# A macaron decoder layer on eight cores: first modulation rows in 8 KB runs, second tile modulated by VectorE, last block in halves

**Trace summary.** How to read it: one execution, slowest core, us unless ns; L and a number is a source line. 1 busy time by engine, 2 the same in 40 slices (tenths; PEclk the granted TensorE clock), 3 DMA queues, 4 the chain that set the end, 5 groups by cost and what they waited for, 6 DMA issues and landing times.

```text
span 2276.7 us, 30888 instructions; the slowest of 8 cores (2268.8 to 2276.7 us)
## 1 busy us (share of the span) xinstructions
PE 2195.9 (96%) x10900; PEld 1031.6 (45%) x10900; DVE 1316.8 (58%) x2025; ACT 582.8 (26%) x883; POOL 382.9 (17%) x448
## 2 busy tenths in 40 slices
PE   2989999999999999998999999999999999999997
PEld 1434444444444555554444444444444444444443
DVE  4316976767675776546678765545454545454524
ACT  4114111111111111145666671111111111111110
POOL 4003311111111110102443442101010101010101
PEclk8999999999999999999999999999999999999998
DMA  9994433433332434635975567312121212121300
GB/s 246 187 212 137 138 145 95 146 96 136 103 139 84 162 116 134 156 94 142 240 187 167 147 155 176 93 65 84 65 83 65 84 65 84 65 84 65 102 1 37
DMA packets 124823, 272.33 MB, mean 120 GB/s; under 512 B 10432, under 2 KB 58688, under 8 KB 124544
## 3 DMA queue, kind: packets, MB, share of 16 engines
q1 hardware_dynamic: 86640, 157.55, 23.7%
q0 software_dynamic: 29392, 97.79, 16.7%
q10 hardware_dynamic: 8640, 15.02, 1.8%
HBM read 232.04 MB, written 75.51 MB: 135 GB/s over the span
## 4 chain that ended last, share of the span: by engine, by line
PE 91%; DMA 3%; DVE 2%; issue 2%; ACT 1%; SPq 1%; POOL 0%; DVEq 0%; ACTq 0%; POOLq 0%
PE ps L314 53%; PE ps L321 25%; PE ps L408 4%; PE ps L339 3%; PE ps L348 3%; DMA t_hT<-scr_n 1%; DMA t_W<-adaT 1%; PE ps L377 1%; DVE t_stt L748 1%; PE ps L364 1%; PE ps L382 1%; PE ps L391 0%; SPq L1222 0%; DMA t_W<-wgu 0%; DVE t_xs L833 0%
## 5 line engine op out<-in xcount | busy, mean ns | idle before, releaser
L314 PE MATMUL ps<-t_hT,t_W 128*128 128x512 bf16 (+1 forms) x5968 | 1238.9, 370 | 8.1 <-ACT t_xs L702 6.5
L314 PEld LDWEIGHTS ps<-t_hT,t_W 128*128 128x128 bf16 x5968 | 583.8, 98 | 660.3 <-issue 15.6
L321 PE MATMUL ps<-t_W,t_aT 128*128 128x512 bf16 x2860 | 621.1, 379 | 2.9 <-DVE t_aT L744 2.9
L744 DVE TENSOR_TENSOR t_aT<-ps,t_sg 128x512 bf16<-128x512 f32 (+1 forms) x374 | 248.0, 664 | 568.0 <-ACT t_sg L535 567.9
L535 ACT ACTIVATE t_sg<-ps 128x512 bf16<-128x512 f32 (+1 forms) x374 | 216.1, 578 | 1281.4 <-PE ps L314 1226.1
L321 PEld LDWEIGHTS ps<-t_W,t_aT 128*128 128x128 bf16 x2860 | 279.7, 98 | 340.2 <-issue 4.6
L1055 POOL TENSOR_TENSOR t_rs<-t_rs,t_mhalf 128x1 f32<-128x1 f32 x187 | 162.3, 868 | 1402.8 <-DVE t_rs L755 1402.0
L748 DVE BATCH_NORM_STATS2 t_stt<-t_xs 128x6 f32<-128x512 f32 x366 | 234.4, 682 | 27.5 <-DMA t_xs<-x_c 9.6
L988 DVE TENSOR_TENSOR ps<-ps,t_gate 128x512 f32<-128x512 f32 x122 | 84.7, 695 | 185.5 <-PE ps L321 185.5
L541 ACT ACTIVATE t_hT<-t_hT,t_msc 128x512 bf16<-128x512 bf16 (+1 forms) x124 | 86.5, 779 | 160.7 <-DMA t_hT<-scr_n 160.7
L408 PE MATMUL ps<-t_W,t_aT 128*128 128x512 bf16 x512 | 115.7, 379 | 0.0
(11 more groups left out here) (125 smaller groups left out, 1061.0 us busy)
## 6 DMA issues: line engine op xcount, KB each, us to landing
t_xs<-scr_x SPq DMA_DIRECT2D x92, 512.0 KB, 4.4
scr_x<-t_xs POOLq DMA_DIRECT2D x65, 512.0 KB, 3.1
t_xs<-x_c SPq DMA_DIRECT2D x57, 512.0 KB, 4.7
t_xs<-adaT SPq DMA_DIRECT2D x48, 512.0 KB, 4.4
t_W<-wgu POOLq DMA_DIRECT2D x44, 512.0 KB, 11.7
out_c<-t_xs POOLq DMA_DIRECT2D x32, 512.0 KB, 3.0
scr_n<-t_xs ACTq DMA_DIRECT2D x53, 256.0 KB, 2.0
t_hT<-scr_n SPq DMA_DIRECT2D x52, 256.0 KB, 6.1
```

What stands on the lines that cost most here:

```text
L314: ins = e.matmul(ps[:, b + gu, 0:T], lhsT=W[:, o:o + 128], rhs=H[0][:, 0:T // 32, kc, :], start=(kc == 0), stop=(kc == 7))
L321: ins = e.matmul(ps[:, k, :], lhsT=aT[:, fc, b * 128:(b + 1) * 128], rhs=W[:, o:o + 512], start=(fc == 0), stop=(fc == NFC - 1))
L744: e.tensor_tensor(out=aT[:, fc, 0:T], in0=ps[:, b + 1, 0:T], in1=sgt[:, fc % 2, 0:T], op=ALU.mult).then_inc(*up("act", (f, t, fc)))
```

**Timings so far.**

- time, median of 3 runs: 2341.96 us (2276.84 to 2382.01)
- time of the profiled execution: 2278.2 us
- span of the profiled execution, slowest core: 2276.7 us (cores 2268.8 to 2276.7)
- TensorE matmul busy: 2195.9 us (96%)
- VectorE busy: 1316.8 us (58%)
- ScalarE busy: 582.8 us (26%)
- GpSimd busy: 382.9 us (17%)
- TensorE's share of the chain that ended last: 91%

**Computes.**

```python
mod = (jax.nn.silu(c) @ w_ada[l] + b_ada[l]).reshape(b, N_MOD, D_MODEL)
sh1, sc1, g1 = mod[:, 0], mod[:, 1], mod[:, 2]
...
h = modulate(x, sh1, sc1)                # layer_norm(x) * (1 + scale) + shift
y = swiglu(h, ffn1_w_gate[l], ffn1_w_up[l], ffn1_w_down[l])
x = layer_norm(ALPHA * x + 0.5 * g1[:, None, :] * y, ln1_g[l], ln1_b[l])
...
h = modulate(x, sh3, sc3)
y = swiglu(h, ffn2_w_gate[l], ffn2_w_up[l], ffn2_w_down[l])
x = layer_norm(ALPHA * x + 0.5 * g3[:, None, :] * y, ln3_g[l], ln3_b[l])
```

**Patch.** It has three parts.

- Start. `adaT` is laid out so that neighbouring chunks are neighbours in a row. The first 16 chunks are loaded by 9 DMAs (seven of two chunks, two of one) in place of 16; two of these go ahead of `x` and two blocks of `x` follow each of the first two. GpSimd issues the first weight page once chunks 10 and 11 have landed (before: chunk 12), the others once chunk 14 has.
- Second tile. VectorE modulates `hT` in place of ScalarE, and TensorE's first gate-and-up chunk waits for the eight slices of `hT` one by one in place of the last one.
- End. The last block's residual and statistics run in two halves, the first once its half of the product is there; the last scale and shift run in halves, each stored by SyncE as it is done (before: one store by GpSimd).

```diff
@@ -29,6 +29,7 @@
 MODS = range(2, 8)
+FIRST_ADA = [0, 2, 4, 6, 8, 10, 12, 14, 15]
 DOT_FC = (3, 4, 7, 8, 11, 12, 15, 16)
@@ -189,7 +190,7 @@
     c_row = din("c_row", [1, D])
-    adaT = din("adaT", [72, 128, D])
+    adaT = din("adaT", [9, 128, 8 * D])
     bcol_d = din("bcol", [128, 72])
@@ -272,7 +273,7 @@
         n0_v = [nrow[0], nrow[1], nrow[2], aTt[:, 0:D]]
-        stage = [page(17 + j).bitcast(F32) for j in range(16)]
+        stage = page(17, 16).bitcast(F32)
         x2_v = [page(p).bitcast(F32) for p in (31, 32)]
@@ -287,6 +288,11 @@
+        def chunk(a, n=1):
+            return adaT[a // 8][:, a % 8 * D:(a % 8 + n) * D]
@@ -458,10 +464,10 @@
                         pass
-                    elif t:
+                    elif t and (f, t) != (0, 1):
                         e.wait_ge(*at("h_act", ("ffn", f, t, 7)))
                     for fc in range(8 if (f, t) == (1, 0) else 0, NFC):
-                        gateup(f, t, fc, nb * 128, (lambda kc: ("h_act" if kc % 4 < 2 else "h_dve", ("ffn", 0, 0, kc))) if (f, t, fc) == (0, 0, 0) else None)
+                        gateup(f, t, fc, nb * 128, (lambda kc: ("h_act" if t == 0 and kc % 4 < 2 else "h_dve", ("ffn", 0, t, kc))) if f == 0 and t < 2 and fc == 0 else None)
                         if f == 0 and t == last0 and 9 <= fc < 13:
@@ -691,7 +697,7 @@
                         store_row(f, blk, row_slot(tiles[t + 1].index(blk)))
-                    if t + 1 < len(tiles):
+                    if t + 1 < len(tiles) and (f, t) != (0, 0):
                         modulate(("ffn", f, t + 1), 2 * f, 0, len(tiles[t + 1]), range(8))
@@ -817,6 +823,8 @@
                 s, tag = stat_slot(f, blk, kind > "p3"), ("post" if kind < "p4" else "next", f, blk)
+                if kind == "p1" and (f, blk) == (1, 31):
+                    return
                 if kind == "p1":
@@ -871,6 +879,24 @@
+            def last_half(k, h):
+                v = xs[3][:, h * 512:(h + 1) * 512]
+                e.wait_ge(*at("xld3", ("res", 1, 31)))
+                e.wait_ge(*at("gated", (1, 7, 3, h)))
+                e.tensor_tensor(out=v, in0=ps[:, k + h, :], in1=v, op=ALU.add).then_inc(*up("last_resid", h))
+                e.wait_ge(*at("last_resid", h))
+                e.bn_stats(out=stt[:, 2, h, :], in_=v).then_inc(*up("sums", ("post", 1, 31) if h else "last0"))
+            def last_scale():
+                s, tag = stat_slot(1, 31, 0), ("post", 1, 31)
+                e.wait_ge(*at("root", tag))
+                e.wait_ge(*at("centre", tag))
+                for h in range(2):
+                    v = xs[3][:, h * 512:(h + 1) * 512]
+                    e.scalar_tensor_tensor(out=v, in0=v, scalar=rs[:, s, 1:2], in1=lnb[:, h * 512:(h + 1) * 512], op0=ALU.mult,
+                                           op1=ALU.add).then_inc(*up("last_post", h))
@@ -924,8 +950,9 @@
             for j in range(16):
-                e.wait_ge(*at(f"ada{j}"))
-                dot(stage[j], j)
+                if j in FIRST_ADA:
+                    e.wait_ge(*at(f"ada{j}"))
+                dot(stage[:, j * D:(j + 1) * D], j)
                 if j % 8 == 7:
@@ -978,6 +1005,7 @@
                     if f == 0 and t == 0:
+                        modulate(("ffn", 0, 1), 0, 0, 4, range(8))
                         continue
@@ -987,7 +1015,9 @@
                                             op=ALU.mult).then_inc(*up("gated", (f, t, b, h)))
-                            if h == 1:
+                            if (f, t, b) == (1, 7, 3):
+                                last_half(k, h)
+                            elif h == 1:
                                 e.wait_ge(*at(f"xld{b}", ("res", f, blks[b])))
@@ -996,7 +1026,7 @@
                 if f == 1:
-                    step(1, 7, "p3", 31)
+                    last_scale()
                     break
@@ -1130,8 +1160,10 @@
                 first_root(i, ("first", i))
-            e.wait_ge(*at("ada12"))
+            e.wait_ge(*at("ada10"))
             for fc in range(NFC):
+                if fc == 1:
+                    e.wait_ge(*at("ada14"))
                 if fc >= 17:
@@ -1216,10 +1247,11 @@
             e.dma_start(out=crow[:], in_=c_row.partition_broadcast(128)).then_inc(*up("c_ld", None, 16))
-            for i in range(4):
-                e.dma_start(out=x0_v[i], in_=x_c[i]).then_inc(*up(f"x0_{i}", "first", 16))
-            for j in range(16):
-                e.dma_start(out=stage[j], in_=adaT[j]).then_inc(*up(f"ada{j}", None, 16))
+            for i, j in enumerate(FIRST_ADA):
+                n = (FIRST_ADA + [16])[i + 1] - j
+                e.dma_start(out=stage[:, j * D:(j + n) * D], in_=chunk(j, n)).then_inc(*up(f"ada{j}", None, 16))
+                for b in range(2 * i, 2 * i + 2) if i < 2 else []:
+                    e.dma_start(out=x0_v[b], in_=x_c[b]).then_inc(*up(f"x0_{b}", "first", 16))
@@ -1407,8 +1439,12 @@
                     load_h(("ffn", 1, t + 1), 2, TILES1[t + 1], 0)
-            for b in range(4):
+            for h in range(2):
+                e.wait_ge(*at("last_post", h))
+                e.dma_start(out=out_c[31][:, h * 512:(h + 1) * 512], in_=xs[3][:, h * 512:(h + 1) * 512]).then_inc(*up("last_st", h, 16))
+            for b in range(3):
                 e.wait_ge(*at(f"xst{b}", ("out", 28 + b)))
+            e.wait_ge(*at("last_st", 1))
@@ -1472,7 +1508,7 @@
     shared = {
-        "adaT": np.ascontiguousarray(f32(w_ada[0]).T).reshape(72, 128, D),
+        "adaT": np.ascontiguousarray(f32(w_ada[0]).T.reshape(9, 8, 128, D).transpose(0, 2, 1, 3)).reshape(9, 128, 8 * D),
         "bcol": np.ascontiguousarray(f32(b_ada[0]).reshape(72, 128).T),
```

More of the change, by code:

```diff
@@ L1209, in ada_load @@
                 a = 8 * (t + 1) + j
-                e.dma_start(out=xs[j % 3][:], in_=adaT[a]).then_inc(*up(f"xld{j % 3}", ("ada", a), 16))
+                e.dma_start(out=xs[j % 3][:], in_=chunk(a)).then_inc(*up(f"xld{j % 3}", ("ada", a), 16))
             def gate_out(i):
@@ L1236, in sync @@
                 v, name = gspot[j]
-                e.dma_start(out=v, in_=adaT[16 + j]).then_inc(*up(name, ("ada", 16 + j), 16))
+                e.dma_start(out=v, in_=chunk(16 + j)).then_inc(*up(name, ("ada", 16 + j), 16))
             e.wait_ge(*at("down", (0, 0, 3, 1)))
```

**Outcome.** New time over old: 0.9953, so close to no change.

The changed kernel takes 2266.68 us (median of 7 executions); its ratio to the kernel before is 0.9953, with a 95% interval of 0.9942 to 0.9964. Of the profiled 2278.2 us of before that is 10.7 us. The median of before, 2341.96 us, comes from longer executions, whose clocks are not on record (in others as long, the cores of one half of the chip were granted a lower clock); the ratio leaves such executions out, and its executions of before took 2276.84 to 2278.39 us.

A forecast was written before the change was run, and what follows sets the result against it. TensorE, busy 96% of the span, was taken as the bound, with gains only where it stands still: 7 to 10 us at start and second tile, about 2 at the tail. From 2278.2 us that gave 2267 us, range 2256 to 2340.

The forecast's parts named there:

- its largest term, the second tile: Second tile: modulation on VectorE lets PSUM copies run once products are done; 7 to 10 us less, start included.
- The base: Whole kernel: the forecast gain was subtracted from the profiled 2278.2 us, giving 2267 us.
- The tail's term: After the last matmul: half of statistics and residual go under matmuls, half the scaling precedes its store; about 2 us.
- The start's term: Kernel start: earlier weight page and last modulation chunks meet at about 42.5 us, 2 us sooner.
- The sum of 9 to 12 us: Whole kernel: second tile with start, 7 to 10 us, plus tail, about 2 us; 0.5% in all.
- The range: Whole kernel: 2256 to 2340 us, its upper part allowing for longer executions such as those behind the 2341.96 us median.
- One step of it: Second tile: TensorE starts about 0.5 us after the rows land, at 163, or 1 or 2 us earlier following the start.
- Order or engine: Second tile: copies run as soon as products are done, and the first matmul needs one slice only; no separate sizes.
- The doubt in the prediction: Kernel start: 2 us sooner is no gain by itself if the second tile still waits for the same load.
- The strongest way to the other side: Start: page and chunks share full DMA engines, TensorE starts 3 us later, second tile's rows land later; 2282 us, chance unstated.

**Where the prediction failed, and what of it held.**

The main cause of the gain is the second tile. Before, ScalarE modulated its input in 5.74 us and only then copied the four finished products out of PSUM, so TensorE, which had no free bank, stood still for 5.0 to 6.5 us on every core and then ran for 3.0 to 4.5 us at half the granted clock. With the modulation on VectorE it doesn't stand still. The kernel with this part and the new tail, and the old start, took 2267.02 us against 2278.32 us before on the same chip; 3.8 of these 11.3 us are the tail by the traces, and 7.5 us are the second tile.

Three steps of the prediction failed, and the mechanism of its largest term, the second tile, held. The base failed: the gain was taken off one profiled execution, while the median of before, 2341.96 us, was 64 us longer. The tail's term was mis-sized: 2 us, measured 3.8, as the store was counted as half a scaling. The start's term was mis-sized too: the first matmul 2 us sooner and the second tile 1 or 2 us with it, measured 1.0 us and nothing at the end. That 2267 us was forecast and 2266.68 us measured is partly luck, because the last two errors cancel.

- *The base.* The sum of 9 to 12 us, or 0.5%, holds: the ratio of 0.9953 is 10.7 us. But 2267 us was reckoned from the profiled 2278.2 us. Set beside the median of before, 2341.96 us, it reads as a gain of 75 us, or 3.2%, which the executions behind the ratio don't show. The range was stretched to 2340 us to cover such executions, so it reached 62 us above the profiled execution and could not have told a gain from a loss.
- *The second tile, 7 to 10 us with the start.* Right in mechanism and near in size: 5.4 us of idle time and about 1.8 us of half clock in the trace of before, in the mean of the cores, and 7.5 us by the runs. One step of it was off. TensorE was expected to start half a microsecond after the rows land, with the landing as the bound, and so to gain 1 or 2 us more from an earlier start. In the changed kernel the rows land at 158.2 to 161.0 us, ahead of TensorE's own last product, on all eight cores, and the bound is TensorE itself. In the kernel before they had landed 0.3 to 1.8 us ahead of it too. The landing counts where it comes late: with this part alone, on another chip, one core idled 1.48 us, as its rows landed at 166.27 us.
- *Order or engine.* The prediction named both, the copies no longer behind the modulation and the first slice instead of all eight, and did not say which counts. With ScalarE kept for both jobs, the copies first and the wait by slices, the kernel was 3.9 us faster than before by its ratio of 0.9983 (2277.73 us; 1.6 to 6.2 us in the interval), half or more of the gain. The timelines say that it took both: with the copies first, the last slice was ready some 7 us after TensorE's last product, and with the modulation first, no bank was free before 169.2 us on the slowest core. Each alone would have left a pause as long as before, by this estimate from the rows. The rest needs the second engine: eight slices take 2.67 us on VectorE, 0.33 us each, and 5.74 us on ScalarE. The Trainium skill, "VectorE: DVE Perf Modes", section "The perf-mode tier table", puts `tensor_scalar` on bf16 in SBUF, as this is, in VectorE's fastest mode, four times the plain rate; the trace shows the speed, and no run here shows the mode.
- *The start, 2 us sooner, "not a gain by itself".* On one chip the first matmul came 1.0 us sooner, at 43.3 us in place of 44.3 in the mean of the cores, not 2. On top of the other two parts it was worth nothing that shows: the whole change took 2267.32 us with it and 2267.02 us without. Alone it gave 2280.39 us against 2281.79 us, with an interval that just holds no change. The doubt in the prediction was right, its size was not: it had the earlier page and the last chunks meet at 42.5 us, and in the changed kernel the modulation chunk that VectorE waits for lands at 40.8 us, so that modulation and TensorE begin at 42.6 and 43.5 us on the slowest core. The strongest way to the other side, that page and chunks share the full DMA engines, is thus half true: the chunks pay for the page, and the modulation starts at 42.1 us in the mean in place of 41.6, but TensorE doesn't start later. The rows of the second tile followed the start, 1.3 us sooner on one chip, as the prediction had it, but TensorE was not waiting for them. Of the 1.0 us half is gone after the first chunk of matmuls, which took 5.9 us in place of 5.4 in the mean of the cores; why it took longer wasn't tried.
- *The larger runs.* Nothing of the time shows that two chunks in 8 KB runs load faster than one in 4 KB runs. The Trainium skill, "DMA: Bandwidth & Descriptors", section "Bandwidth", advises batching DMAs to 1 MiB or more for three quarters of the peak. Here 16 loads of 512 KB, queued together, moved 332 GB/s between 10 and 35 us, and the seven of 1 MB, with two of 512 KB, 339 GB/s: the packets got fewer (2330 and 1528), the rate about 2% higher (on one chip, in the mean of the cores, 330 and 339 GB/s).
- *The tail, 2 us.* The mechanism was right, and the size was the term most off: 3.8 us on every core (16.9 to 17.0 us before, 13.1 to 13.2 after). The prediction counted halves of operations on VectorE. With the halves kept and the old single store by GpSimd put back, the tail took 16.0 us: the halves are worth 1.0 us, and the two stores by SyncE 2.8 us, which the prediction had only as half a scaling of 1.28 us. Of the 2.8 us, 1.4 come from the first byte leaving sooner and 1.4 from a shorter time between the last byte and the end of the span, 5.3 us in place of 6.7. The Trainium skill, "DMA: Bandwidth & Descriptors", section "Issuing engine by pattern", calls the DMAs of SyncE and ScalarE generally faster than GpSimd's; the trace agrees in direction, with 2.8 us for the queue and the halves together.

The terms add up: 7.5 us at the second tile, 3.8 us in the tail, nothing for the start, 11.3 us in the run without the start and 10.7 us by the ratio of the whole change. The 7.5 us are what is left of the 11.3 when the tail is taken off. The second tile's part was run alone too, on another chip: five of six executions are about 6 us shorter than before, and the sixth, of 2307.14 us, leaves the ratio of 0.9995 (0.9954 to 1.0036) undecided.

**What to carry to other kernels.**

When an engine that frees a buffer also prepares the next input, look at which of the two it does first: a late load at its head holds back work that has long been ready. Try the order first, together with a wait for the first piece of the input in place of the last, which needs no other engine and gave half or more here, and then the second engine. Where full DMA engines limit the start, one load that overtakes another may only move the wait: here the first page was issued 2.9 us sooner in the mean of the cores (36.0 and 33.1 us) and TensorE started 0.8 us sooner (43.8 and 43.0). Follow the earlier start to the next wait before you count it. For the last store of a kernel, count from the last operation to the end of the span, not only the operations: the way the bytes leave was worth more than the halves of arithmetic. And name the executions that a forecast time stands for: one taken off a single short execution says something else beside a median of long ones.

**What the runs showed of the hardware that was not expected.**

- The pause of 6.5 us at the second tile left TensorE at half the granted clock for some 4.4 us, so that the stall cost about a third more than its idle time; in the mean of the cores it was 5.4 us of pause and 1.8 us more.
- The same eight slices of 128 x 512 in bf16, scale and shift by one column each, took 2.67 us on VectorE and 5.74 us on ScalarE.
- The last 512 KB in one store by GpSimd ended the span 2.8 us later than the same bytes in two stores by SyncE, on all eight cores within 0.1 us. Half of that lies behind the last byte: 6.7 us from it to the end of the span in place of 5.3.
